# Layer 1's first modulation third computed in layer 0's mixer, filter inputs loaded in the first stage, and query blocks placed at every third slot of the gather stream

## The edit

Three things change. Layer 1's modulation stage no longer loads its eight chunks and no longer computes; layer 0's mixer takes them as a third round of eight, two behind each of jobs 9 and 10 and four behind job 11, and stores the result, so that layer 1's modulation only loads the vectors. The filter's five inputs are loaded in the modulation stage, and the other small tables of the mixer go through SyncE's queue. In the PEER stage only the first three heads' queries (six blocks) stand ahead of the stream; the other ten blocks stand at slots 1, 4, 7, ... 28, with their scores two slots behind each second block. The first 36 slots use six row buffers in turn, and all twelve are used afterwards.

```diff
+    def vectors_in(eng):
+        for i, part in enumerate((1, 0)):
+            for s in range(2):
+                eng.dma_start(modc[:, i, s, :], mod[s, part * D:(part + 1) * D].rearrange("(p k) -> p k", k=KT)
+                              ).then_inc(modc_in, 16)
+
...
-            for k in range(4):
-                load(k)
             if l == 0:
+                for k in range(4):
+                    load(k)
                 sp.dma_start(x[:, 0:2, :], a["x"][0].rearrange("(t p) d -> p t d", p=P)).then_inc(x_in, 16)
                 sp.dma_start(x[:, 2:4, :], a["ctx"][0].rearrange("(t p) d -> p t d", p=P)).then_inc(ctx_in, 16)
-            for k in range(4, KT):
-                load(k)
+                for k in range(4, KT):
+                    load(k)
             for i in range(2):
                 sp.dma_start(raw[:, i].rearrange("p k n -> p (k n)"), a["w_in"][l, X0 // SC + i]).then_inc(raw_in, 16)
-            for j in range(ADA_COLS):
-                sp.wait_ge(ada_added, j + 1)
-                sp.dma_start(mod[:, j * BC:(j + 1) * BC], brow[32 * j:32 * j + 2, :]).then_inc(first_stored, 16)
-            sp.wait_ge(first_stored, 16 * ADA_COLS)
-            for i, part in enumerate((1, 0)):
-                for s in range(2):
-                    sp.dma_start(modc[:, i, s, :], mod[s, part * D:(part + 1) * D].rearrange("(p k) -> p k", k=KT)
-                                 ).then_inc(modc_in, 16)
+            if l == 0:
+                for j in range(ADA_COLS):
+                    sp.wait_ge(ada_added, j + 1)
+                    sp.dma_start(mod[:, j * BC:(j + 1) * BC], brow[32 * j:32 * j + 2, :]).then_inc(first_stored, 16)
+                sp.wait_ge(first_stored, 16 * ADA_COLS)
+                vectors_in(sp)
...
+            else:
+                vectors_in(act)
...
+            for dst, src in ((zT[0:EMB, :], a["k_z"]), (w1[0:EMB, :], a["hy_f_w1"][l]), (vecs[0:HID, :], a["hy_vecs"][l]),
+                             (w2[0:HID, :], a["hy_f_w2"][l]), (w3[0:HID + 1, :], a["hy_f_w3b"][l])):
+                act.dma_start(dst, src).then_inc(filter_in, 16)
...
-            act.wait_ge(ada_ready, 1)
...
-            for k in range(4 if l == 0 else 0, KT):
-                ada(k)
+            if l == 0:
+                for k in range(4, KT):
+                    ada(k)
...
-    N_CHUNKS = 2 * KT
+    ROUNDS = [(l, 1), (l, 2)] + ([(l + 1, 0)] if need_ctx else [])
+    N_CHUNKS = KT * len(ROUNDS)
...
+    def ada_bank(n):
+        return 6 + n % 2
+
+    def chunks_at(j):
+        if N_CHUNKS == 2 * KT:
+            return range(2 * (j - 1), 2 * j) if 1 <= j <= KT else range(0)
+        return range(2 * (j - 1), 2 * j) if 1 <= j < 11 else range(20, N_CHUNKS) if j == 11 else range(0)
...
-            chunks(0, 5)
+            chunks(0, 3)
+            for n, (layer, r) in enumerate(ROUNDS):
+                for j in range(ADA_COLS):
+                    c0 = (ADA_COLS * r + j) * BC
+                    sp.dma_start(brows[n][32 * j:32 * j + 2, :], a["b_ada"][layer, c0:c0 + BC].partition_broadcast(2)
+                                 ).then_inc(brow_in, 16)
+            sp.dma_start(dec, a["k_decay"]).then_inc(tables_in, 16)
+            chunks(3, 5)
             load(AHEAD + 2)
             chunks(5, 9)
+            sp.dma_start(FF, a["k_fwd"]).then_inc(tables_in, 16)
             load(AHEAD + 3)
             chunks(9, 13)
             load(AHEAD + 4)
-            chunks(13, N_CHUNKS)
-            store(1)
+            chunks(13, 17 if need_ctx else 16)
+            store(0)
             sp.dma_start(F, a["k_fwd"][:, 0:4:2, 0:FREQ_TILES, :]).then_inc(dft_in, 16)
             sp.dma_start(G, a["k_inv"]).then_inc(dft_in, 16)
             load(AHEAD + 5)
-            store(2)
-            for i in range(AHEAD + 6, N_PROJ):
+            if need_ctx:
+                chunks(17, 20)
+            store(1)
+            if need_ctx:
+                chunks(20, 21)
+                load(AHEAD + 6)
+                chunks(21, N_CHUNKS)
+                store(2)
+            for i in range(AHEAD + (7 if need_ctx else 6), N_PROJ):
                 load(i)
-            sp.wait_ge(mod_stored, 16 * 2 * ADA_COLS)
+            sp.wait_ge(mod_stored, 16 * len(ROUNDS) * ADA_COLS)
...
-            for dst, src in ((zT[0:EMB, :], a["k_z"]), (w1[0:EMB, :], a["hy_f_w1"][l]), (vecs[0:HID, :], a["hy_vecs"][l]),
-                             (w2[0:HID, :], a["hy_f_w2"][l]), (w3[0:HID + 1, :], a["hy_f_w3b"][l])):
-                act.dma_start(dst, src).then_inc(filter_in, 16)
-            act.dma_start(dec, a["k_decay"]).then_inc(tables_in, 16)
...
+                    if need_ctx:
+                        add_bias(2)
...
-                    pe.wait_ge(filter_in, 16 * N_FILTER)
...
-                if 1 <= j <= N_CHUNKS // 2:
-                    for c in (2 * (j - 1), 2 * (j - 1) + 1):
-                        pe.wait_ge(chunk_in[c % NB], 16 * (c // NB + 1))
-                        ada_rounds(pe, S, ada_w[c % NB], ada_bank(1 + c // KT), c % KT).then_inc(ada_used, 1)
+                for c in chunks_at(j):
+                    if c == 2 * KT:
+                        pe.wait_ge(ada_added, ADA_COLS)
+                    pe.wait_ge(chunk_in[c % NB], 16 * (c // NB + 1))
+                    ada_rounds(pe, S, ada_w[c % NB], ada_bank(c // KT), c % KT).then_inc(ada_used, 1)
...
+    N_EARLY = 36
 
     def buf_of(n):
-        return n % NR
+        return n % NE if n < N_EARLY else (n - N_EARLY + NE) % NR
...
+    FIRST_HEADS = 3
+    C0 = 2 * FIRST_HEADS
+    BLOCK_EVERY = 3
+
+    def block_at(c):
+        return BLOCK_EVERY * (c - C0) + 1
+
+    def scores_at(h):
+        return block_at(2 * h + 1) + 2
...
 
             for n in range(N_SLOTS):
+                if n == 0:
+                    block_low(C0)
+                    block_low(C0 + 1)
+                for c in range(C0 + 2, HP):
+                    if n == block_at(c - 2) + NE + 2:
+                        block_low(c)
                 if n % TOPK == 0:
                     pool.wait_ge(idx_ready, n // TOPK + 1)
-                if n == NE:
+                if n == N_EARLY:
...
+            def routing(n):
+                for c in range(C0, HP):
+                    if n == block_at(c) + 1:
+                        query_out(c)
+                        if c + 2 < HP:
+                            high(c + 2)
+                for h in range(FIRST_HEADS, PEER_H):
+                    if n == scores_at(h) + 1:
+                        for t in range(NQT):
+                            scores_out(h, t)
...
 
             for g in range(NQT * GROUPS):
+                routing(GS * g - 1)
+                routing(GS * g)
                 if g % HG == 4 and g // HG + 2 < N_HEADS:
...
+            def routing(n):
+                for c in range(C0, HP):
+                    if n == block_at(c):
+                        query(c)
+                for h in range(FIRST_HEADS, PEER_H):
+                    if n == scores_at(h):
+                        scores(h)
...
+                routing(n)
```

More of the change, by code:

```diff
@@ L179, in ada_add_bias, with filter_inputs @@
                                     in1=brow[side, :], op0=ALU.add, op1=ALU.add)
+def filter_inputs(at):
+    return at(170, TX), at(171, HID), at(171.25, HID), at(171.5, 4), at(160, 2 * HY)
 def modulation(l, S):
@@ L192, in modulation @@
     h_parts, hT, raw, w_parts = S["h_parts"], S["h_whole"], S["raw"], S["w_parts"]
[L194 to L198, removed]
+    ada_w = [at(kib, ADA_COLS, BC) for kib in (108, 116, 124, 132, 140, 148, 176, 184)]
+    brow = at(172, BC)
+    modc = at(174, 2, 2, KT)
+    cin = at(174.5, 2, KT)
+    csig = at(174.75, 2, KT)
+    zT, w1, w2, vecs, w3 = filter_inputs(at)
     csilu = S["csilu"]
@@ L202, in modulation @@
     chunk_in = [sem(f"ada_chunk_in{k}") for k in range(KT)]
-    small_in = sem("small_in")
-    N_SMALL = 4
+    small_in, filter_in = sem("small_in"), sem("filter_inputs_in")
+    N_SMALL, N_FILTER = 4, 5
     cond_in, brow_in = sem("conditions_in"), sem("ada_bias_in")
@@ L256, in _ @@
                 act.dma_start(cin[:, 1, :], a["c_ctx"].rearrange("(p t) -> p t", t=KT)).then_inc(cond_in, 16)
-            for j in range(ADA_COLS):
-                act.dma_start(brow[32 * j:32 * j + 2, :], a["b_ada"][l, j * BC:(j + 1) * BC].partition_broadcast(2)
-                              ).then_inc(brow_in, 16)
+                for j in range(ADA_COLS):
+                    act.dma_start(brow[32 * j:32 * j + 2, :], a["b_ada"][l, j * BC:(j + 1) * BC].partition_broadcast(2)
+                                  ).then_inc(brow_in, 16)
+            else:
+                vectors_in(act)
             if l == 0:
@@ L277, in _ @@
             act.wait_ge(small_in, 16 * N_SMALL)
+            act.wait_ge(filter_in, 16 * N_FILTER)
             if l == 0:
@@ L285, in _ @@
                 dve.tensor_tensor(csilu[:], cin, csig, ALU.mult).then_inc(silu_ready, 1)
[L286 to L289, removed]
```

(82 more changed lines are left out.)

## The program it belongs to

```python
for l in range(DEPTH):                                   # DEPTH = 2, D = 1024
    need_ctx = l < DEPTH - 1
    mod = silu(c) @ w_ada[l] + b_ada[l]                  # 6 vectors of 1024; mod_c alike for the context
    sh1, sc1, g1, sh2, sc2, g2 = split(mod, 6)
    h = x * (1 + sc1) + sh1                              # hc alike
    y, yc = mixer_sublayer(h, hc, ...)                   # attention, attention, convolution by a filter
    x = layer_norm(ALPHA * x + g1 * y)
    h = x * (1 + sc2) + sh2
    x = layer_norm(ALPHA * x + g2 * peer(h))             # ctx alike in layer 0 only
# the convolution's filter, made of constants and weights alone
hdn = sin(fr1 * (z @ w1 + b1)); hdn = sin(fr2 * (hdn @ w2 + b2)); k = hdn @ w3 + b3
# peer(h): 8 heads, 16 experts a head and token
q = h @ w_q                                              # 1024 -> 8 heads x 2 halves x 128
s = q . sub_keys;  idx, gate = top_k and softmax of s
a = gelu(h . u_tab[idx]);  out = sum(a * gate * v_tab[idx])
```

## The kernel as it stood

| | |
|---|---|
| median of 3 runs | 3373.31 us (3373.02 to 3374.43) |
| the profiled execution's own time | 3372.84 us |
| its span | 3371.0 us |
| TensorE busy | 2312.2 us (69%) |
| VectorE busy | 1995.0 us (59%) |
| GpSimd busy | 1347.4 us (40%) |
| ScalarE busy | 891.9 us (26%) |
| gathers (one queue) | 805.36 MB, 57.6% of the DMA engines' span |
| all transfers | 978.02 MB, mean 290 GB/s |

### One profiled run, no edit

How to read it: one execution, slowest core, us unless ns; L and a number is a source line. 1 busy time by engine, 2 the same in 40 slices (tenths; PEclk the granted TensorE clock), 3 DMA queues, 4 the chain that set the end, 5 groups by cost and what they waited for, 6 DMA issues and landing times. The chain is left out here.

```text
span 3371.0 us, 36520 instructions
## 1 busy us (share of the span) xinstructions
PE 2312.2 (69%) x13236; PEld 1189.2 (35%) x13236; DVE 1995.0 (59%) x4963; ACT 891.9 (26%) x2054; POOL 1347.4 (40%) x911
## 2 busy tenths in 40 slices
PE   4998999878565656555565565489887855565555
PEld 2677577766111111111111111157687711111111
DVE  2344702452777777787778775334613667778775
ACT  1213822223222222222222221122543322222221
POOL 1223053333444444444444443123165544444441
PEclk7999999989777776777777777589998877667776
DMA  6612022314999999999999999472134299999996
GB/s 248 234 51 100 2 77 87 111 64 167 421 421 420 422 421 421 421 421 421 421 419 411 421 421 391 164 294 100 51 112 144 102 409 421 421 421 421 421 421 285
DMA packets 140344, 978.02 MB, mean 290 GB/s; under 512 B 18048, under 2 KB 19106, under 8 KB 23684
## 3 DMA queue, kind: packets, MB, share of 16 engines
q0 software_dynamic: 110592, 805.36, 57.6%
q1 hardware_dynamic: 26496, 165.03, 13.3%
q10 hardware_dynamic: 3076, 5.30, 0.4%
HBM read 974.48 MB, written 1.15 MB: 289 GB/s over the span
## 5 line engine op out<-in xcount | busy, mean ns | idle before, releaser
L1632 PE MATMUL ps<-arena 64*64 64x512 f32 x6144 | 1134.2, 875 | 810.2 <-ACT arena L1386 808.7
L1332 POOL DMA_INDIRECT arena<-in_peer_rows,arena x768 | 890.9, 1160 | 1018.9 <-PE ps L1632 924.0
L1528 DVE SCALAR_TENSOR_TENSOR arena<-arena 128x1024 f32<-128x1024 f32 x768 | 935.2, 1224 | 397.6 <-DMA arena<-in_peer_rows,arena 396.0
L1632 PEld LDWEIGHTS ps<-arena 64*64 64x64 f32 x6144 | 262.0, 179 | 1678.8 <-ACT arena L1386 1353.4
L595 POOL TENSOR_TENSOR mixer_w_low<-arena,mixer_w_high 128x2048 fp32r<-128x2048 f32 x66 | 308.6, 4676 | 514.3 <-ACT mixer_w_high L616 514.3
L1413 ACT ACTIVATE arena<-arena 128x2 f32<-128x2 f32 x384 | 78.1, 203 | 978.1 <-DVE arena L1528 977.5
L1386 ACT ACTIVATE arena<-ident,arena 128x64 f32<-128x64 f32 x768 | 225.3, 340 | 406.1 <-DVE arena L1553 406.1
L340 PE MATMUL ps<-mixer_h_high,mixer_w_high 128*128 128x512 f32 (+1 forms) x704 | 154.1, 363 | 30.5 <-PEq L163 20.7
L616 ACT ACTIVATE mixer_w_high<-arena 128x2048 fp32r<-128x2048 f32 x66 | 125.8, 1907 | 90.8 <-PEq L962 90.8
L340 PE MATMUL ps<-mixer_h_low,mixer_w_high 128*128 128x512 f32 (+1 forms) x704 | 142.3, 346 | 0.0
L340 PEld LDWEIGHTS ps<-mixer_h_high,mixer_w_high 128*128 128x128 f32 x704 | 115.8, 196 | 70.1 <-issue 54.2
(11 more groups left out here) (226 smaller groups left out, 3081.0 us busy)
## 6 DMA issues: line engine op xcount, KB each, us to landing
arena<-in_w_in SPq DMA_DIRECT2D x54, 1024.0 KB, 4.8
arena<-in_w_ada SPq DMA_DIRECT2D x48, 1024.0 KB, 8.8
arena<-in_peer_w_q SPq DMA_DIRECT2D x16, 1024.0 KB, 4.8
arena<-in_peer_rows,arena POOLq DMA_INDIRECT x768, 23.0
arena<-in_w_out SPq DMA_DIRECT2D x8, 1024.0 KB, 4.7
arena<-mod SPq DMA_DIRECT2D x12, 512.0 KB, 7.4
arena<-in_na_bias SPq DMA_DIRECT2D x2, 2048.0 KB, 9.6
arena<-in_w_br_a SPq DMA_DIRECT2D x4, 1024.0 KB, 4.8
```

Source lines behind the costliest of these rows:

```text
L1332: pool.indirect_dma_start(out=rows[buf_of(n)], out_offset=None, in_=table, in_offset=bass.IndirectOffsetOnAxis(ap=idx[:, t % 2, s:s + 1], ...
L1528: dve.scalar_tensor_tensor(out=rows[b][:, 0:D], in0=rows[b][:, 0:D], scalar=1.0, in1=h2[:, t, :], op0=ALU.mult, op1=ALU.mult, accum_out=ac ...
L1632: ins = pe.matmul(acc(t)[side, bank, :], diag[own, n % ND, :], rows[b][own, D + half * 512:D + (half + 1) * 512], start=n % SLOTS == 0, st ...
```

## Measured

Faster: a run takes 1.2% less time than it did.

The changed kernel takes 3333.11 us, median of 4 runs (3331.22 to 3334.57), beside 3373.87 us before in the same sessions: 40.8 us less, a ratio of 0.9877 with a 95% interval of 0.9864 to 0.989.

A forecast was written before the change was run, and what follows sets the result against it. TensorE was taken to wait in layer 1's modulation and for filter inputs in both mixers, DMA to bound the PEER gathers. Terms: 24 + 20 - 13 + 3 + 16 = 50 us gained, giving 3322 us, between 3295 and 3350.

The forecast's parts named there:

- The modulation stage: Layer 1's modulation: the chunk loads and the wait for the sums leave the stage, about 24 of 31 us gained.
- The price of the moved chunks: Layer 0's mixer: eight more chunks, 7.6 us, with an exposed load and a later bias about 13 us lost.
- both waits: Layer 0's mixer: exposed load for the last group's fourth chunk, and a later bias; both within the 13 us.
- The filter inputs: Both mixers: loading one stage earlier gives back nearly all of the 9.19 and 11.59 us waits, 20 us.
- The streams: PEER stages: gathers start ahead of ten query blocks; layer 0 gains about 3 us, layer 1 about 16.
- its rounds: PEER openings: three slots take about 12 us in layer 0, 9 in layer 1; transfers alone need 7.6.
- the earlier start: PEER streams: start moves from 770.83 to first slots at 835.63 in layer 0, 2666.21 to 2709.99 in layer 1.
- the pace of the opening: Layer 0's PEER opening: about 12 us for three slots.
- The mechanism in the openings: PEER openings: only six row buffers turn over, and ScalarE waits in order for each block's result; little gained.
- The rival, a lower clock in the openings: PEER openings: TensorE granted only 1.2 GHz, blocks cost 54 and 29 us more, about 3400 us; slower, chance 0.05.

## Review

### Why the prediction was right in sum and wrong in three terms

The forecast was 3322 us, 3295 to 3350; measured were 3333.1 us, 40.8 us less than before where some 50 were expected. The main cause of the gain is double: the filter's inputs, which are now in memory when the mixers begin, and layer 0's stream of gathers, which now starts ahead of ten of its sixteen query blocks. Loaded by the mixers again, the inputs cost 19 us (ratio to before 0.9933 for 0.9877). With both PEER stages as before, 20 us are lost (0.9937), 19.1 us of them in layer 0's stage. The part of the change that does most to the code, layer 1's modulation third computed in layer 0's mixer, alone measured 0.9992 (0.9982 to 1.0002) of the time before: no difference that can be told.

**The modulation stage (said: 24 us of 31) held.** It went from 48.5 to 26.5 us, 22.1 us, in the changed kernel, and to 26.3 or 26.4 us in every other kernel measured with the move.

**The price of the moved chunks (said: 13 us) was too small, and this step failed.** With the move alone layer 0's mixer grew by 18.1 us. Eight chunks at 0.95 us are 7.6 us, as said. In the changed kernel the last chunk was waited for 3.56 us, since it can only be loaded into the ring of three when the first chunk of its group is used, and the bias, behind the last spectrum on VectorE, another 3.53 us where 0.83 us of idle time was before; both waits had been named. What was not counted is what comes next: the matmuls behind the waits ran slower (the last spectra 11.22 us for 10.54, the transposes 3.58 us for 2.2), at a granted clock of 0.88 of the full 2.4 GHz from 163 to 192 us, where it was 1.00 from 160 to 190 us before. Some 2 us more are spread over the rest of the stage and not explained. So 22 us won in one stage were paid for with 18 in another.

**The filter inputs (said: 20 us) held, almost by the row.** The waits of 9.19 and 11.59 us behind the first jobs are gone; layer 1's mixer is 12.0 us shorter. With the inputs loaded by the mixers again, layer 0's mixer grows by 8.4 and layer 1's by 14.1 us. A small price was missed: layer 0's modulation took 57.7 to 58.8 us in the five kernels that load the inputs there, and 55.6 to 57.1 us in the three that don't.

**The streams (said: 3 us in layer 0, 16 in layer 1) came out the other way round, 17.6 us gained and 1.9 us lost.** The sum, 16 for 19, hides two errors; that they nearly cancel is luck. The forecast did not write out how 3 and 16 come from its rounds: ten rounds of 12 and of 9 us in place of 7.6 cost 44 and 14 us, which would leave some 21 of the 64.8 us that it gave the earlier start in layer 0, and 30 of the 43.8 in layer 1.
- In layer 0 the pace of the opening was forecast well, 12 us for three slots against 11.4 measured (102.3 us for nine rounds). What was wrong is the loss set against the start: the first gather leaves 55.8 us earlier in its stage, and some 40 us of that are lost again, as the gathers moved 37.17 MB in the first 136 us, where it was 53.87. The forecast let nearly all of the start be lost. It also took it from the wrong row: 770.83 us is where the ninth block begins, and the ten blocks that moved begin at 756.87, so that the stretch up to the first slots was 78.8 us and not 64.8. In TensorE's timeline before:

```profile
756.87 2.07 PE L1600 MATMUL ps<-h_high_p,w_high_p 128*128 128x512 f32 x8
```

- In layer 1 the start moves much less, by 23.2 us. There the blocks are so short that VectorE's choice of the experts of the first head, which the ten other blocks used to hide, is what the first gather waits for (its row names VectorE), and TensorE then idles 19.16 us ahead of its first slot. In the rounds, 9.7 us where 9 were forecast and the transfers need 7.6, the gathers lose some 26 us (41.61 MB for 52.60 in 132 us), so nothing is left.

**The mechanism in the openings was half of it.** The forecast blamed ScalarE, which waits for a block's result ahead of the next GELU, and six buffers in one breath, with a single price. ScalarE's wait in layer 1's opening in the changed kernel:

```profile
2646.72 0.59 ACT L1440 ACTIVATE arena<-ident,arena 128x64 f32<-128x64 f32 x2 [1.57 <-DVE arena L1609]
2653.03 0.38 ACT L1402 ACTIVATE arena<-ps 128x256 f32<-128x256 f32 x1 [5.73 <-PE ps L1656]
2653.32 1.05 ACT L1394 ACTIVATE w_high_p<-arena 128x1024 fp32r<-128x1024 f32 x1
2654.26 0.20 ACT L1469 ACTIVATE arena<-arena 128x2 f32<-128x2 f32 x1
```

The GELU at 2654.26 needs nothing from the block; its dot products were done at 2648.9. It stands behind 5.73 us of waiting for the block (L1402) and the copy of a later block's weights (L1394). The Trainium skill, "TensorE: Matmul & The Clock Gate", section "Architectural detail: the array is 16× 32×32, not 1× 128×128", says that ScalarE's queue is strictly first in, first out; the four rows agree. With ScalarE's fetch of a block's result two slots later PEER took 11.6 us less in layer 0 and 8.5 us less in layer 1; with nine row buffers in place of six in layer 1's opening, its PEER stage took 9.9 us less; with both, layer 1 took 22.6 us less, and the kernel 3301.2 us, a ratio of 0.98. Nine rounds of layer 1's opening took 4.7 us less with the later fetch, 3.7 less with nine buffers, and 15.2 less with both: each limit hides part of the other.

**The rival, a lower clock in the openings (1.2 GHz in place of 2.4), did not come.** It would have made the time about 3400 us. The granted clock there rose instead, from 0.74 to 0.92 in layer 0 and from 0.73 to 0.82 in layer 1 of the full 2.4 GHz. TensorE, which idled between short bursts of a slot before, is now busy with blocks in between.

### What to carry to other kernels

Work moved from a stage that waits into one that is busy is priced there in full: its own time, the tail of its buffer ring, and what its last result holds up; here 22 us were won and 18 paid. Small loads that the next stage needs first are cheap to issue a stage earlier, and here they were worth as much as the large rebuilding. When work is mixed into a stream bound by transfers, read which in-order engine waits for the mixed-in result ahead of work of the stream, and count the buffers for the longer turn; where the trace shows two waits side by side, lift both before judging either.

### What the runs showed of the hardware

VectorE waits for GpSimd in the openings. GpSimd's half of each block's split (L1344, 2.4 us) now falls among VectorE's dot products, and one that starts beside it takes 3.45 us in place of 1.22. From the timelines of VectorE and of GpSimd, after:

```profile
803.29 1.22 DVE L1584 SCALAR_TENSOR_TENSOR arena<-arena 128x1024 f32<-128x1024 f32 x1
...
805.36 3.45 DVE L1584 SCALAR_TENSOR_TENSOR arena<-arena 128x1024 f32<-128x1024 f32 x1 [0.84 <-DMA arena<-in_peer_rows,arena]
```

```profile
805.34 2.38 POOL L1344 TENSOR_TENSOR w_low_p<-arena,w_high_p 128x1024 fp32r<-128x1024 f32 x1
```

The dot product takes 2.2 us more, nearly the whole of the other's 2.38, so it looks as if it waited rather than ran slower. A second pair agrees: the multiplication L1609, of which the median is 0.16 us, took 2.31 us when it began 0.1 us behind such a GpSimd instruction of 2.39 us, and both ended at 823.0 us:

```profile
820.73 2.31 DVE L1609 TENSOR_TENSOR arena<-arena 128x2 f32<-128x2 f32 x1
```

```profile
820.62 2.39 POOL L1344 TENSOR_TENSOR w_low_p<-arena,w_high_p 128x1024 fp32r<-128x1024 f32 x1
```

The Trainium skill, "SBUF — State Buffer", section "SBUF: two separate sides", says that these two engines share a pair of ports as an exclusive lock, held for a whole instruction, which a VectorE instruction with two inputs in SBUF needs when the GpSimd instruction reads SBUF; these rows agree. What it costs the openings in all was not measured by a run of its own.
